# Token rows first on the weight queue, and transposes ahead of the modulation sums

### Which function is being tuned?

```python
mod = jax.nn.silu(c) @ mod_w[l] + mod_b[l]            # 1024 -> 6*1024
mod_c = jax.nn.silu(c_ctx) @ mod_w[l] + mod_b[l]
sh1, sc1, g1, sh2, sc2, g2 = jnp.split(mod[:, None, :], 6, axis=-1)
...
hx = rms_norm(x, norm1_g[l]) * (1 + sc1) + sh1        # 512 rows
hc = rms_norm(ctx, norm1_g[l]) * (1 + csc1) + csh1    # 256 rows
... = split_proj(hx @ w_in[l])                        # 1024 -> 2304 columns
... = split_proj(hc @ w_in[l])
```

### What was edited?

The token rows are loaded as six transfers on SP's queue, one for each tile with a semaphore of its own, after the constants and ahead of the first modulation chunk. The row constants (gains of the query and key norms, sink, router biases) move behind the fifth chunk, with a semaphore `rows_in` that VectorE and ScalarE wait for later. PE transposes all six tiles before the first modulation sum, and ScalarE squares all tiles and copies halves two tiles behind, before it copies the first sum's rows. The tile semaphores also take over the counting for the expert outputs that are read back at a layer's end.

```diff
-        latents_in, context_in = sem("latents_in"), sem("context_in")
+        rows_in = sem("rows_in")
...
-            for layer in range(DEPTH):
-                sp.dma_start(row[:, layer, :], rows[layer].partition_broadcast(P)).then_inc(consts_in, 16)
+            for i in range(NT):
+                src = x[0, i * P:(i + 1) * P, :] if i < XT else ctx_tokens[0, (i - XT) * P:(i - XT + 1) * P, :]
+                sp.dma_start(xres[:, i, :], src).then_inc(tile_in[i], 16)
...
                     load_chunk(layer, j)
+                    if layer == 0 and j == MOD_FIRST:
+                        for m in range(DEPTH):
+                            sp.dma_start(row[:, m, :], rows[m].partition_broadcast(P)).then_inc(rows_in, 16)
...
-            pe.wait_ge(consts_in, 80)
+            pe.wait_ge(consts_in, 48)
...
                     if kind == "mod":
-                        if 1 <= n < MOD_FIRST:
-                            h1_transposes(0, 2 * n - 2, 2 * n)
+                        if n == 0:
+                            h1_transposes(0, 0, NT)
...
-            ve.wait_ge(consts_in, 80)
+            ve.wait_ge(consts_in, 48)
             for layer in range(DEPTH):
-                own(nc.vector.tensor_scalar(nsink[:, layer, :], row[:, layer, 4 * HD:4 * HD + 4], -1.0, None, ALU.mult))
                 tokens_in(layer)
                 clear_pads(layer)
+                ve.wait_ge(rows_in, 32)
+                own(nc.vector.tensor_scalar(nsink[:, layer, :], row[:, layer, 4 * HD:4 * HD + 4], -1.0, None, ALU.mult))
...
                 if layer == 0:
-                    ac.wait_ge(*((latents_in, 16) if i < XT else (context_in, 16)))
+                    ac.wait_ge(tile_in[i], 16)
...
                         if n == 0:
-                            for i in range(XT):
-                                rms_of_tokens(layer, i)
+                            for i in range(NT + 2):
+                                if i < NT:
+                                    rms_of_tokens(layer, i)
+                                if i >= 2:
+                                    turn_half(i - 2)
                         mod_sums(n)
-                        if n == 0:
-                            for i in range(XT, NT):
-                                rms_of_tokens(layer, i)
-                        if n < MOD_FIRST - 1:
-                            for i in (2 * n, 2 * n + 1):
-                                turn_half(i)
                         continue
...
-            po.dma_start(xres[:, 0:XT, :], x.rearrange("o (i p) n -> p (o i) n", p=P)).then_inc(latents_in, 16)
-            po.dma_start(xres[:, XT:NT, :], ctx_tokens.rearrange("o (i p) n -> p (o i) n", p=P)).then_inc(context_in, 16)
```

More of the change, by code:

```diff
@@ L312, in hybrid_flow_block @@
         y_psum, y_ready = sems("y_psum"), sems("y_ready")
-        y_loaded = [sem(f"y_loaded_tile{i}_") for i in range(NT)]
+        tile_in = [sem(f"tile_in{i}_") for i in range(NT)]
         y_added, x_done, g2_ready = sems("y_added"), sems("x_done"), sems("g2_ready")
@@ L477, in _ @@
                             for i in range(tiles_of(layer - 1)):
-                                sp.wait_ge(y_loaded[i], 16 * layer)
+                                sp.wait_ge(tile_in[i], 16 * (layer + 1))
                     load_chunk(layer, j)
+                    if layer == 0 and j == MOD_FIRST:
+                        for m in range(DEPTH):
+                            sp.dma_start(row[:, m, :], rows[m].partition_broadcast(P)).then_inc(rows_in, 16)
                 tiles = tiles_of(layer)
@@ L1453, in combine @@
                 y = y_pair[i]
-                ve.wait_ge(y_loaded[i], 16 * (layer + 1))
+                ve.wait_ge(tile_in[i], 16 * (layer + 2))
                 nc.vector.scalar_tensor_tensor(out=xres[:, i, :], in0=y[:, 0, :], scalar=gates[:, 0, i:i + 1],
@@ L1675, in attention @@
                 units = units_of(layer)
+                ac.wait_ge(rows_in, 32)
                 ac.wait_ge(qkv_psum, QKV_UNITS * layer + QKV_UNITS)
@@ L1724, in experts @@
                 rows = 4 * tiles_of(layer) * P
-                ac.wait_ge(consts_in, 80)
+                ac.wait_ge(consts_in, 48)
                 ac.wait_ge(scattered[layer], 16 * blocks)
@@ L1730, in experts @@
                     ac.dma_start(y_pair[i], y_dram[layer][0:rows, :].rearrange("(c i p h) n -> i p c (h n)", c=2, p=P, h=2)[i]
-                                 ).then_inc(y_loaded[i], 16)
-            ac.wait_ge(consts_in, 80)
+                                 ).then_inc(tile_in[i], 16)
+            ac.wait_ge(consts_in, 48)
             nc.scalar.activation(cond[:, :, :], cond[:, :, :], ACT.Silu).then_inc(cond_ready, 1)
@@ L1853, in _ @@
                     po.reg_add(count, q, 2)
-                    po.wait_ge(consts_in, 80)
+                    po.wait_ge(consts_in, 48)
                     po.wait_ge(xgT_psum[layer], count)
```

### Where does the old version spend its time?

The page is one execution under the profiler, slowest core; times in us unless marked ns, Lnnn a source line. Parts: engine busy times, 40 slices in busy tenths (PEclk is TensorE's granted clock), DMA queues, the critical chain, the costliest instruction groups (busy, mean ns, idle before and its releaser), DMA issues.

```text
span 1887.6 us, 26705 instructions
## 1 busy us (share of the span) xinstructions
PE 1640.0 (87%) x9796; PEld 958.7 (51%) x9797; DVE 682.0 (36%) x1679; ACT 308.5 (16%) x694; POOL 227.9 (12%) x360
## 2 busy tenths in 40 slices
PE   4999999989869999999795899999969979777772
PEld 2455446744646556665353444675546546444441
DVE  2184655653542122222122677563531111111112
ACT  3111126641200000000000401562200000000000
POOL 0000010000012122222121000000012112111111
PEclk9999999999879999999998999999979999999997
DMA  9348146021469999899998603101469999999994
GB/s 383 160 202 349 75 203 274 2 68 56 162 254 426 426 425 427 339 425 425 427 425 335 266 0 158 65 2 34 182 262 426 425 425 426 426 426 426 426 422 181
DMA packets 54328, 530.67 MB, mean 281 GB/s; under 512 B 11896, under 2 KB 12568, under 8 KB 24832
## 3 DMA queue, kind: packets, MB, share of 16 engines
q1 hardware_dynamic: 35744, 487.04, 61.7%
q0 software_dynamic: 15808, 32.39, 4.5%
q10 hardware_dynamic: 2720, 10.49, 1.5%
HBM read 520.87 MB, written 26.28 MB: 290 GB/s over the span
## 4 chain that ended last, share of the span: by engine, by line
PE 61%; DMA 29%; DVE 6%; ACT 2%; issue 1%; POOL 0%; ACTq 0%; POOLq 0%; DVEq 0%
DMA ring<-in_e_down_dram 26%; PE ps L794 22%; PE ps L574 9%; PE ps L606 7%; PE ps L745 7%; PE ps L653 2%; PE ps L668 2%; PE ps L524 2%; PE ps L684 2%; DMA xres<-in_ctx_tokens_dram 2%; PE ps L656 2%; DMA r<-y_dram 1%; PE ps L782 1%; PE ps L728 1%; PE ps L824 1%
## 5 line engine op out<-in xcount | busy, mean ns | idle before, releaser
L794 PE MATMUL ps<-ring,r 128*64 128x256 f32 (+1 forms) x3920 | 534.5, 427 | 80.2 <-DMA ring<-in_e_up_dram 33.7
L794 PEld LDWEIGHTS ps<-ring,r 128*64 128x64 f32 x3920 | 310.1, 138 | 289.7 <-issue 132.4
L794 PE MATMUL ps<-r 128*64 128x256 f32 (+1 forms) x1760 | 238.2, 423 | 31.4 <-DMA r<-in_e_up_dram 14.0
L1412 DVE TENSOR_TENSOR r<-r,ps 128x128 f32<-128x128 f32 x142 | 34.5, 284 | 540.2 <-PE ps L794 540.2
L794 PEld LDWEIGHTS ps<-r 128*64 128x64 f32 x1760 | 141.0, 137 | 120.6 <-issue 54.2
L574 PE MATMUL ps<-r,ring 128*128 128x512 f32 (+1 forms) x480 | 176.7, 527 | 3.7 <-ACT r L1546 2.1
L606 PE MATMUL ps<-ring,r 128*128 128x512 f32 (+1 forms) x384 | 158.1, 566 | 0.0
L745 PE MATMUL ps<-ring,r 128*128 128x512 f32 x320 | 139.2, 594 | 1.4 <-DVE r L1181 1.4
L574 PEld LDWEIGHTS ps<-r,ring 128*128 128x128 f32 x480 | 90.8, 191 | 91.2 <-issue 80.5
L1432 DVE TENSOR_TENSOR r<-ps,r 128x512 f32<-128x512 f32 x71 | 49.1, 692 | 215.3 <-PE ps L794 215.3
L1709 ACT ACTIVATE r<-ps 128x256 f32<-128x256 f32 x71 | 27.3, 384 | 558.9 <-PE ps L794 558.9
(11 more groups left out here) (195 smaller groups left out, 1423.5 us busy)
## 6 DMA issues: line engine op xcount, KB each, us to landing
ring<-in_e_gate_dram SPq DMA_DIRECT2D x44, 2048.0 KB, 41.0
ring<-in_e_up_dram SPq DMA_DIRECT2D x44, 2048.0 KB, 29.4
ring<-in_e_down_dram SPq DMA_DIRECT2D x44, 2048.0 KB
ring<-in_w_mod_dram SPq DMA_DIRECT2D x24, 2048.0 KB, 18.9
r<-in_e_gate_dram SPq DMA_DIRECT2D x20, 2048.0 KB
r<-in_e_up_dram SPq DMA_DIRECT2D x20, 2048.0 KB
r<-in_e_down_dram SPq DMA_DIRECT2D x20, 2048.0 KB
ring<-in_w_in_dram SPq DMA_DIRECT2D x8, 2048.0 KB, 7.9
```

The source lines that it names most:

```text
L794: mm = pe.matmul(ps[g * B:(g + 1) * B, bank, 0:width], x, w[:, k, g * width:(g + 1) * width], start=(k == first), stop=(k == last), tile_p ...
```

### How long did it take before?

| | before |
|---|---|
| time, median of 3 runs | 1892.74 us (1892.51 to 1894.68) |
| profiled execution: its time, its span | 1889.43 us, 1887.6 us |
| PE busy | 1640.0 us (87%) |
| VectorE (DVE), ScalarE (ACT), GpSimd (POOL) busy | 682.0, 308.5, 227.9 us |
| DMA | 530.67 MB, 281 GB/s in the mean |
| first 50 us: PE waited for the first modulation chunk | 19.3 us |
| constants, smalls, conditions by transfer | 651.5, 162.0, 128.0 KB |
| row constants, router weights | 2 of 148.0 KB, 144.0 KB |

### What did the forecast say?

Chunk landings were to bound the start: fifth chunk in at 39.4 us, fourth giving 39.7, so projections 10.0 us earlier. Nearly all was to reach the end: 1892.7 - 9.7 = 1883.0 us, range 1879 to 1887.

### Did it help?

The edit hardly moved the run time (-0.26%).

| | before | after |
|---|---|---|
| median of 6 runs | 1892.62 us (1889.57 to 1894.68) | 1886.59 us (1884.52 to 1888.61) |
| profiled execution: its time, its span | 1889.43, 1887.6 us | 1888.61, 1886.7 us |
| first projection begins in the trace | 49.71 us | 44.03 us |

The ratio is 0.9974, with a 95% interval of 0.9964 to 0.9985. Of 1892.6 us that is 4.9 us less, between 2.8 and 6.8. It is not the quotient of the two medians, which lie 6.0 us apart and have 0.9968, inside the interval; against the median of 16 later runs of the kernel before (1889.99 us, see the experiments) the median after is 3.4 us less. I had forecast 9.7 us less. With 4.9 us less the time is 1887.8 us, just above my range of 1879 to 1887; the median of the six runs is just inside it.

The account below looks back on a forecast made before the run.

Parts of the forecast that it names:

- What the change removes: Layer 0 start: conv projections wait until 49.71 us behind the last token rows, context tiles landing at 31.90; that wait goes.
- My reading of that chain: Kernel before: after context tiles land at 31.90 us, three rounds of transposes, sums, copy and turn follow, last from 44.54.
- The new limits are landings.: First 50 us: fifth chunk in at 39.4 us, fourth chunk's landing gives 39.7; projections start 10.0 us earlier.
- filling for time in which PE waited: Start of the kernel: the transposes fill time in which PE waited for the first modulation chunk.
- my sum: Projection start: fourth modulation chunk landing at 34.5 us, then 5.2 us from its sums to the first projection, giving 39.7.
- The landing that I had worked out for the fourth chunk: Start of the kernel: the fourth modulation chunk lands 4.9 us earlier, at 34.5 us.
- a lower clock in some matmuls: PE idling between chunks runs some matmuls at a lower clock, costing perhaps one of the 10 us.
- My way to a slower kernel: PE keeps its lower clock through first projection step: another 10.5 us, sums and turns 2 more; about 1895 us; slower 0.03.
- the lead is passed on: From 49.70 to 150 us PE is busy 100.29 of 100.30 us, so nearly all of the 10 us reaches the end.

### Why the prediction had the sign right and the size wrong

**What the change removes was right.** In the kernel before, the projections of layer 0 waited for the context rows, which landed at 31.9 us beside the weight chunks. Loaded first, they are in 10.5 us after their issue. With the new loads alone, and PE and ScalarE in their old order, the kernel had 0.9975 of the old time; the whole change has 0.9974 (0.9964 to 0.9985, 4.9 us less). Loading the token rows ahead of the chunks is the main cause of the gain. That run also had the row constants moved behind the fifth chunk, and the two moves were not tried apart; as an estimate, the 0.30 MB of row constants at 362 GB/s are 0.8 us of transfer, while the chain of waits of the kernel before ran through the context rows. My reading of that chain was loose in one place: behind the context rows come two full rounds of modulation sums (from 39.13 and 44.54 us) and not three. The other half of the change, alone on the old loads, made the kernel slower by 0.48%: the projections began at 56.11 us instead of 49.71.

**The step that failed: "The new limits are landings."** I had taken the new start of the projections from the bytes ahead of the fourth and fifth chunk (39.4 and 39.7 us), and treated the transposes as filling for time in which PE waited. But in the changed kernel nothing waits for a chunk. The projections began at 44.03 us, behind a chain of work: from 13.14 us on, six tiles in three pairs, each pair 5.67 us after the one before; then three rounds of 3.61 us each (PE sums a chunk's rows, ScalarE copies the result, PE turns it into columns); and 5.2 us from the fourth sums to the projections. The first sums started at 27.95 us, though their chunk can be in at 20.2, where it landed with the new loads alone. From the first sums to the projections it is 16.1 us of work (3 x 3.61 + 5.2), and only the last 5.2 us stood in my sum, behind the landing of the fourth chunk. The fourth sums began at 38.8 us, not at 34.5: that is the 4.3 us between the forecast start (39.7) and the measured one, and most of the 4.8 us by which the gain fell short.

The landing that I had worked out for the fourth chunk, 34.5 us, is close to the measured one, but in part by luck. With VectorE's copies moved up by one tile PE did wait for this chunk, until 34.93 us. In that trace the transfers moved 383 GB/s in the first 32 us and not 362, with which the 12.6 MB ahead would have been in at about 33 us; and 13.5 MB had been moved by 34.9 us, 0.9 more than I had counted ahead of it. The two errors nearly cancel.

**What I should have read.** All durations of the loop stand in the trace of the kernel before: a square of 1.04 us, a root of 0.29, a reciprocal of 0.16, a scaling of 0.75, copies of 0.58 and 0.69, and 3.49 us for 16 transposes (two tiles) by a PE that had been idle. The code shows that VectorE copies its half of a tile only after it has scaled the tile three further on, and that transposes of a tile wait for the halves of the one two before. Put in a row, they give about 5.3 us for a pair of tiles, and with the hand-overs between engines (0.14 us from VectorE to PE, less elsewhere) they come near the 5.67 us. Two runs show that this loop set the start: with VectorE's copies a tile earlier the first sums began at 22.9 us instead of 28.0, and with PE kept busy by transposes of the identity at 25.6. The first of them doesn't price the copy alone, as the fourth to sixth tiles then also took 1.06 to 1.11 us on PE instead of 1.95; how its 5.1 us divide is not shown.

**PE's pace was named, but in the wrong place.** I had allowed for "a lower clock in some matmuls" with perhaps 1 us, of which the sum held 0.3, and only between chunks. The transposes of the changed kernel took 1.95 us for each tile where a busy PE took 1.06, and one of them is in the loop for each pair; keeping PE busy brought the projections forward by 2.35 us. My way to a slower kernel, a first projection step at the lower level throughout, did not come: that step took 12.26 us against 12.17 before. Its price was also too high: twice the 10.52 us of a step at full pace is 8.9 us more than those 12.17, not 10.5 more.

**That the lead is passed on was right as far as it can be measured.** The start came 5.7 us earlier, and the time fell by 4.9 us (2.8 to 6.8). The two profiled executions differ by only 0.9 us: the lead was still 5.6 us at 257 us, and two falls of PE to 1.2 GHz in the kernel after then took 5.0 us, against a smaller loss of the kernel before in the same part.

### What carries over to other kernels?

When a load stops being the limit, work out the chain of small instructions behind it before naming the next load as the limit: list the loop between the engines for one tile, with each engine's order of issue, and add the links. Look for an engine that holds back a short copy behind work on later tiles; here moving such copies up by one tile brought the first sums forward by 5.1 us, part of it because PE, with shorter waits, also ran faster. An order that fills a wait is only good while its own inputs are there: with late tokens the transposes ahead of the sums put the projections back by 6.4 us; with early ones they brought 1.1 us at the second projection step by the traces, and nothing that the times could show.

### What did the runs show of the hardware?

PE that worked in short pieces with idle time between them stayed at its slow pace. In the changed kernel, from 13.1 to 24.4 us, two bursts of 16 transposes took 3.65 and 3.79 us, with 2 us of idle time between; with transposes of the identity ahead of them and in those gaps a tile took 1.06 us. With VectorE's copies moved up, and gaps of 0.3 to 0.8 us, the last three tiles took 1.11, 1.06 and 1.06 us. The page "TensorE: Matmul & The Clock Gate" of the Trainium skill, section "What's actually happening", describes the two levels, 1.2 GHz for an idle array and 2.4 GHz for a busy one, and the two durations of a tile here, 1.95 and 1.06 us, are 1.84 to one, near that ratio.

The column of the granted clock did not show it there. These are two stretches of the kernel after (us from and to, length, busy us and instructions of PE, its weight loads, VectorE, ScalarE and GpSimd, granted PE clock, DMA share, GB/s):

```profile
13.10:18.80 5.70, 3.65 (x16) 3.30 (x17) 3.35 (x7) 5.15 (x12) 0.00 (x0) 1.00 1.05 448
18.80:24.40 5.60, 3.79 (x16) 3.12 (x16) 3.10 (x7) 2.53 (x6) 0.00 (x0) 1.00 1.01 430
```

And one of the kernel before:

```profile
27.50:32.80 5.30, 5.23 (x28) 5.06 (x32) 1.22 (x2) 0.89 (x2) 0.00 (x0) 0.53 0.99 380
```

The granted clock reads 1.00 while the transposes take nearly twice their time; in the kernel before it read 0.53 from 27.5 to 32.8 us for transposes of the same pace. The reason lies in the trace: the one of the kernel after holds no record of the clock before 27.8 us, and a stretch without a record is printed as 1.00. At that record the pace changes: the 16 transposes from 24.48 us took 3.54 us, and the 16 matmuls of the first sums, from 28.02 us, ran at the 1.90 us of all later ones. The durations are the better witness at the start of a trace. The same page, section "Seeing it yourself", warns that clock events of a trace have been seen to be unreliable; here they were not wrong but missing.

PE fell to the lower clock also while it had no idle time. In the kernel after it was busy for all of the 20.0 us from 250 to 270 us, and the granted clock was 0.50 from 267 to 271 us.

Chunks on one queue followed each other at a steady pace: the first modulation chunk was in at 20.2 us (with the new loads alone), the fourth at 34.9 us (with VectorE's copies moved up). That is 4.9 us for each chunk of 2.1 MB, or 427 GB/s.
